# VectorE's order of work in the rotary turn of keys and queries, and the place of the query tables' load

## The edit

In the key stage VectorE now waits first for the rotary keys (krf), swaps both key tiles, multiplies both by their sines, then copies the values, and only then adds. In the query stage the swap and sine product of chunk k stand ahead of the sum of chunk k-1. On the SyncE queue the first two sets of query tables move ahead of the last key tables; the stores of keys and values follow those, and the sum of the fourth query chunk waits for these stores.

```diff
             side.tick(10)
-            dve.wait_ge(*ka.at(("kf", gt)))
             if v == 0:
 
+
+                dve.wait_ge(*ka.at(("krf", gt)))
+                dve.stream_shuffle(tmpf[3][64:96, :n], krf[64:96, :n], SWAP8).then_inc(*kd.inc(("rsh", gt)))
+                dve.wait_ge(*ka.at(("kf", gt)))
                 dve.stream_shuffle(tmpf[1][:, :n], tmpf[0][:, :n], SWAP16).then_inc(*kd.inc(("ksh", gt)))
                 dve.wait_ge(*rk_ld.at(gt))
+                dve.wait_ge(*kd.at(("rsh", gt)))
+                dve.tensor_tensor(tmpf[3][64:96, :n], tmpf[3][64:96, :n], rk[3][64:96, :n], ALU.mult).then_inc(*kd.inc(("rb", gt)))
                 dve.wait_ge(*kd.at(("ksh", gt)))
                 dve.tensor_tensor(tmpf[1][:, :n], tmpf[1][:, :n], rk[1][:, :n], ALU.mult).then_inc(*kd.inc(("kb", gt)))
+            dve.wait_ge(*km.at(("v", gt)))
+            nv = n // 128
+            pv = ps[bk.of[("v", gt)]][:, 0:n].rearrange("p (t g d) -> p t g d", t=nv, g=2)
+            if v:
+                dve.tensor_copy(vout[:, c0 // 128:c0 // 128 + nv, :].rearrange("p t (g d) -> p t g d", g=2), pv).then_inc(*kd.inc(("vo", gt)))
+            for g in range(2):
+                dve.tensor_copy(VG[:, k0 // 128:k0 // 128 + nv, 128 * g:128 * g + 64], pv[:, :, g, :]).then_inc(*kd.inc(("v", gt)))
+            if v == 0:
                 dve.wait_ge(*kp.at(("k", gt)))
                 dve.wait_ge(*kd.at(("kb", gt)))
                 dve.tensor_tensor(tmpf[1][:, :n], tmpf[1][:, :n], tmpf[2][:, :n], ALU.add).then_inc(*kd.inc(("kc", gt)))
-                dve.wait_ge(*ka.at(("krf", gt)))
-                dve.stream_shuffle(tmpf[3][64:96, :n], krf[64:96, :n], SWAP8).then_inc(*kd.inc(("rsh", gt)))
-                dve.wait_ge(*kd.at(("rsh", gt)))
-                dve.tensor_tensor(tmpf[3][64:96, :n], tmpf[3][64:96, :n], rk[3][64:96, :n], ALU.mult).then_inc(*kd.inc(("rb", gt)))
                 dve.wait_ge(*kp.at(("r", gt)))
...
-            dve.wait_ge(*km.at(("v", gt)))
-            nv = n // 128
-            pv = ps[bk.of[("v", gt)]][:, 0:n].rearrange("p (t g d) -> p t g d", t=nv, g=2)
...
         for bi, (gt, grp, lt, n, v) in enumerate(ATT_BLOCKS):
-            for c in range(4):
-                dve.wait_ge(*qac.at(("qf", gt, c)))
-                if v == 0:
-
-                    t = nsw[c % 2]
+            for k in range(5):
+                if k < 4 and v == 0:
+
+                    c, t = k, nsw[k % 2]
+                    dve.wait_ge(*qac.at(("qf", gt, c)))
+                    if c >= 2:
+                        dve.wait_ge(*qd.at(("QG", gt, c - 2)))
                     dve.stream_shuffle(t[:, :n], ntmp[c][:, :n], SWAP16).then_inc(*qd.inc(("sh", gt, c)))
                     dve.wait_ge(*rq_ld[LAT_NO[gt] % 2].at(gt))
                     dve.wait_ge(*qd.at(("sh", gt, c)))
                     dve.tensor_tensor(t[:, :n], t[:, :n], rq[LAT_NO[gt] % 2][1][:, :n], ALU.mult).then_inc(*qd.inc(("b", gt, c)))
+                if k and v == 0:
+                    c, t = k - 1, nsw[(k - 1) % 2]
+                    if bi == 0 and c == 3:
+
+                        dve.wait_ge(*o_st.at("all"))
                     dve.wait_ge(*qp.at(("q", gt, c)))
                     dve.wait_ge(*qd.at(("b", gt, c)))
                     dve.tensor_tensor(t[:, :n], ntmp[c][:, :n], t[:, :n], ALU.add).then_inc(*qd.inc(("c", gt, c)))
...
         rope_out(2048, 256)
-        rope_k(1536)
-        rope_out(2304, 256)
-        for gt, cn in ((2048, 0), (2304, 256)):
-            sp.wait_ge(*kd.at(("v", gt)))
-        sp.dma_start(out=nk_d, in_=kout[:]).then_inc(*o_st.inc("k", 16))
-        sp.dma_start(out=nckv_d, in_=ckvo[:]).then_inc(*o_st.inc("c", 16))
-        sp.dma_start(out=nv_d, in_=vout[:]).then_inc(*o_st.inc("all", 16))
 
         for no in (last_pp - 2, last_pp - 1):
             sp.wait_ge(*nt.at((jobs[no][0], 7)))
             sp.wait_ge(*x_st[no % 2].at(jobs[no][0]))
         for i in range(2):
             rope_q(LAT_BLOCKS[i][0])
+        rope_k(1536)
+        rope_out(2304, 256)
+        for gt, cn in ((2048, 0), (2304, 256)):
+            sp.wait_ge(*kd.at(("co", gt, 1)))
+        sp.dma_start(out=nk_d, in_=kout[:]).then_inc(*o_st.inc("k", 16))
+        sp.dma_start(out=nckv_d, in_=ckvo[:]).then_inc(*o_st.inc("c", 16))
+        sp.dma_start(out=nv_d, in_=vout[:]).then_inc(*o_st.inc("all", 16))
```

More of the change, by code:

```diff
@@ L1610, in dve_prog @@
                     dve.tensor_tensor(QG[grp][:, c, lt:lt + n], t[:, :n], qrs[:, c, :n], ALU.mult).then_inc(*qd.inc(("QG", gt, c)))
-                else:
+                if k and v:
+                    c = k - 1
+                    dve.wait_ge(*qac.at(("qf", gt, c)))
                     dve.wait_ge(*qac.at(("rs", gt, c // 2 * 2)))
```

## What the kernel has to compute

```python
def _rope_1d(x, pos):
    d = x.shape[-1]
    inv = ROPE_THETA ** (-jnp.arange(0, d, 2, dtype=jnp.float32) / d)
    ang = pos[:, None] * inv[None, :]
    cos = jnp.cos(ang)[:, None, :]
    sin = jnp.sin(ang)[:, None, :]
    xf = x.astype(jnp.float32)
    x1, x2 = xf[..., : d // 2], xf[..., d // 2:]
    return jnp.concatenate([x1 * cos - x2 * sin, x2 * cos + x1 * sin], axis=-1).astype(x.dtype)

def _attn_project(h, w_in, q_norm, k_norm, q_a_norm, w_q_b, kv_a_norm, pos):
    u = h @ w_in
    ...
    q = _rmsnorm(u[..., :o1].reshape(bsz, length, GQA_HEADS, GQA_HEAD_DIM), q_norm)
    k = _rmsnorm(u[..., o1:o2].reshape(bsz, length, GQA_KV_HEADS, GQA_HEAD_DIM), k_norm)
    v = u[..., o2:o3].reshape(bsz, length, GQA_KV_HEADS, GQA_HEAD_DIM)
    mq = (_rmsnorm(u[..., o3:o4], q_a_norm) @ w_q_b).reshape(bsz, length, MLA_HEADS, MLA_NOPE + MLA_ROPE)
    ...
    if pos is not None:
        q = _rope_2d(q, pos)
        k = _rope_2d(k, pos)
        mq = jnp.concatenate([mq[..., :MLA_NOPE], _rope_2d(mq[..., MLA_NOPE:], pos)], axis=-1)
        kr = _rope_2d(kr[:, :, None, :], pos)[:, :, 0, :]
    return q, k, v, mq, ckv, kr
```

## Baseline

| what | value |
|---|---|
| time, median of 3 runs | 2757.05 us (lowest 2756.38) |
| the profiled execution's own time | 2758.72 us |
| its span, slowest core | 2757.2 us (cores: 2743.3 to 2757.2) |
| TensorE (PE) busy | 2477.9 us, 90% |
| ScalarE (ACT) busy | 1385.5 us, 50% |
| VectorE (DVE) busy | 1148.4 us, 42% |
| GpSimd (POOL) busy | 178.0 us, 6% |
| keys and values stage | about 1142 to 1283 us of the span |
| queries stage | about 1283 to 1435 us of the span |

### Profiler output for the unedited kernel

The page is one execution under the profiler, slowest core; times in us unless marked ns, Lnnn a source line. Parts: engine busy times, 40 slices in busy tenths (PEclk is TensorE's granted clock), DMA queues, the critical chain, the costliest instruction groups (busy, mean ns, idle before and its releaser), DMA issues.

```text
span 2757.2 us, 40030 instructions; the slowest of 8 cores (2743.3 to 2757.2 us)
## 1 busy us (share of the span) xinstructions
PE 2477.9 (90%) x13592; PEld 1237.1 (45%) x13592; DVE 1148.4 (42%) x1796; ACT 1385.5 (50%) x1922; POOL 178.0 (6%) x253
## 2 busy tenths in 40 slices
PE   3799998899999999747769999999997999999995
PEld 1265554455555555423333333333333555555552
DVE  2521253554202520173655557666547452024204
ACT  2721364554113621354659999899955551133112
POOL 1000000011000000302320000000000000000000
PEclk9899999999999999968889999999998999999998
DMA  9254104499534652543100000000132564346532
GB/s 198 79 130 69 21 12 85 134 160 200 102 54 94 134 118 49 82 132 84 39 20 1 1 1 1 1 1 1 31 84 103 128 153 90 55 94 152 97 58 107
DMA packets 60322, 217.48 MB, mean 79 GB/s; under 512 B 6112, under 2 KB 26944, under 8 KB 55008
## 3 DMA queue, kind: packets, MB, share of 16 engines
q0 software_dynamic: 28496, 109.56, 24.3%
q1 hardware_dynamic: 31632, 105.37, 11.8%
HBM read 277.69 MB, written 43.06 MB: 116 GB/s over the span
## 4 chain that ended last, share of the span: by engine, by line
PE 77%; DVE 9%; DMA 5%; issue 4%; ACT 3%; POOL 1%; SPq 0%; DVEq 0%; ACTq 0%; POOLq 0%
PE psum L623 27%; PE psum L644 13%; PE psum L901 10%; PE psum L919 9%; PE psum L689 5%; PE psum L597 3%; PE psum L729 3%; DVE ntmp L1303 2%; PE psum L540 2%; DVE xblk L1306 2%; PE psum L674 2%; DMA awb<-ada_w 1%; DVE ntmp L1635 1%; DVE ntmp L1333 1%; PE psum L739 1%
## 5 line engine op out<-in xcount | busy, mean ns | idle before, releaser
L623 PE MATMUL psum<-HB,wgu 128*128 128x512 bf16 (+1 forms) x4224 | 768.9, 343 | 0.0
L1277 ACT ACTIVATE pT<-psum 128x1024 bf16<-128x1024 f32 (+1 forms) x608 | 560.1, 999 | 32.1 <-PE psum L901 27.2
L623 PEld LDWEIGHTS psum<-HB,wgu 128*128 128x128 bf16 x4224 | 411.3, 98 | 346.9
L1391 DVE TENSOR_TENSOR actb<-psum,tmpf 128x512 bf16<-128x512 f32 (+1 forms) x264 | 158.5, 601 | 669.1 <-PE psum L623 591.8
L1064 ACT ACTIVATE tmpf<-psum 128x512 f32<-128x512 f32 (+1 forms) x264 | 138.0, 523 | 412.8 <-PE psum L623 412.4
L1635 DVE RECIPROCAL ntmp<-psum 64x512 f32<-64x512 f32 x80 | 268.4, 3355 | 158.2 <-PE psum L919 157.4
L644 PE MATMUL psum<-actb,wdb 128*128 128x512 bf16 (+1 forms) x1716 | 310.2, 344 | 0.0
L644 PEld LDWEIGHTS psum<-actb,wdb 128*128 128x128 bf16 x1716 | 167.9, 98 | 141.2
L1073 ACT ACTIVATE HB<-psum 128x512 bf16<-128x512 f32 (+1 forms) x96 | 50.4, 525 | 320.9 <-PE psum L644 320.9
L1303 DVE SCALAR_TENSOR_TENSOR ntmp<-HB,Gcoef,nrs 128x512 f32<-128x512 bf16 (+1 forms) x168 | 111.8, 666 | 231.4 <-ACT nrs L986 203.0
L901 PE MATMUL psum<-HB,KM 96*128 96x512 bf16 (+1 forms) x608 | 176.9, 371 | 5.7 <-issue 4.2
(11 more groups left out here) (209 smaller groups left out, 2424.4 us busy)
## 6 DMA issues: line engine op xcount, KB each, us to landing
wgu<-wgu POOLq DMA_DIRECT2D x88, 512.0 KB, 7.0
x_scr<-xblk SPq DMA_DIRECT2D x12, 2048.0 KB, 9.5
xblk<-x_scr SPq DMA_DIRECT2D x12, 2048.0 KB, 11.7
wdb<-wdn POOLq DMA_DIRECT2D x26, 704.0 KB, 7.7
xblk<-x SPq DMA_DIRECT2D x8, 2048.0 KB, 10.2
awb<-ada_w POOLq DMA_DIRECT2D x24, 512.0 KB, 13.3
awbx<-ada_w POOLq DMA_DIRECT2D x24, 512.0 KB, 13.4
x_scr<-xblk SPq DMA_DIRECT2D x6, 1024.0 KB, 10.8
```

Source lines behind the costliest of these rows:

```text
L623: i = pe.matmul(ps[b][:, :n], wgu[s][:, kc, half * 128:(half + 1) * 128], HB[gi][:, kc, lt:lt + n], start=(kc == 0), stop=(kc == 7))
L1277: act.activation(pT[u % 4][:, :, :n], psum[:, b:b + 2, :n], AF.Exp, scale=0.125 if HEADS[j][0] == "g" else 96.0 ** -0.5).then_inc(*pe_x.in ...
L1391: dve.tensor_tensor(actb[:, hc, lt:lt + n], ps[bk.of[("u", l, hc, gt)]][:, :n], tmpf[t_i % 4][:, :n], ALU.mult).then_inc(*hid.inc((l, hc, ...
```

## Forecast, written ahead of the run

The prediction took VectorE's 17.27 us idle wait for late query tables as the large term, plus GpSimd round trips. Terms 15 + 6 + 3 - 1 = 23 us gave 2734 us, range 2725 to 2747.

## On the chip

Run time went down by 1.1%.

The changed kernel takes 2725.59 us (median of 4 runs, lowest 2724.09) against 2756.72 us for the kernel before in the same runs. The ratio is 0.9886 with a 95% interval of 0.9863 to 0.9908, so about 31 us are gone. The time lies inside the range that was given, at its lower edge. The profiled execution has a span of 2723.8 us on its slowest core, core 4; the rows of the changed kernel are of that core, those of the kernel before of core 0.

The account below looks back on a forecast made before the run.

Parts of the forecast that it names:

- The key stage: Key stage: value copies, 0.74 us a block, move off each block's end, ahead of the norm wait; about 3 us over six blocks.
- The tables' load: Before the first turned query: earlier query tables remove VectorE's 17.27 us idle; lost TensorE lead mostly absorbed later; counted 15 us.
- The query order: Query stage: swapping ahead hides the 1.30 us GpSimd round trip before 16 sums, 21 us; other waits remain; counted 6 us.
- The wait of the fourth chunk for the stores: Query stage: the fourth chunk now waits for the stores, a loss of at most a microsecond or two; counted 1 us.
- Everything behind only shifts earlier: Everything behind the changed stages: claimed only to start earlier, with no gain or loss counted.

## Looking back

### Why the direction and the range were right, and the terms were not

The forecast was 23 us less: 15 us from the earlier load of the query tables, 6 us from VectorE's new order for the queries, 3 us from its new order for the keys, less 1 us for a wait for the stores. Measured were 31.1 us less (2725.59 us; 2756.72 us before). Two waits of engines went away. VectorE no longer stands 17.27 us for the query tables, and with that the first query block takes 20.63 us in place of 34.97. TensorE no longer waits for a buffer in the key stage, which is 12 us shorter. The later query blocks are 7 us shorter, and attention gave 4 us back. That the forecast was 8 us short comes from the key stage above all. That the range held the time, with 0.6 us to spare at its lower bound, was in part luck: the key stage gained 9 us more than was counted and the tables' load 3 us less, and without the second error the time would have lain below the range.

**The key stage was mis-sized: 3 us forecast, 12.3 us measured.** The prediction counted the copies of the values by their own length, 0.74 us a block, moved off the block's end. But these copies free a PSUM buffer, the place where TensorE's products land, and TensorE's next rotary-key product waits for it. At the end of VectorE's queue they stood behind the wait for the key norm, so TensorE stood idle 3.91, 2.55, 3.41 and 2.29 us before four products in the last blocks, and some of what followed ran at about half speed (eight products of 512 columns in up to 3.55 us, against 1.89 us; the granted clock of the stretch was 0.85 and is 1.00 now). With only VectorE's key order changed the kernel took 2746.90 us in place of 2759.20, and these waits were gone but for one of 2.90 us. With only the value copies moved it took 2751.58 us. The rows for this stood in the trace of before: the length of an instruction was read where the wait of the engine behind it should have been.

**The tables' load was over-sized: 15 us forecast; about 6 us measured alone (2753.04 us in place of 2759.20, not clear of the noise), some 12 us beside the other two parts.** The prediction took the wait of 17.27 us for the tables as the gain, less a little for the lead that TensorE's projections won during it, and expected TensorE's idle time in the later blocks to absorb most of that lost lead. The wait did go, and with this part alone the later blocks grew by only 1.3 us. But the first block itself needs that lead: the first chunk's last product takes ScalarE's reciprocal root for the head norm, which is worked out from TensorE's sums, and these come behind the projections. The trace of before (core 0) has the root and the product that uses it:

```profile
1294.34 1.06 ACT L1247 ACTIVATE qrs<-qrs 128x1024 f32<-128x1024 f32 x1
...
1304.00 0.69 DVE L1610 TENSOR_TENSOR QG<-nsw,qrs 128x512 bf16<-128x512 f32 x1
```

The root was ready at 1295.40 us, so the tables could bring this product forward by 8.6 us at most. With the load alone moved, a wait of 7 to 9 us for the root stood there, and the first block was 9.0 us shorter. With all three parts the load is worth 13.1 us of the first block (33.75 us without it). For one thing, the root comes 8.1 us behind the first swap in every kernel whose value copies were moved, and 10.5 to 12.2 us behind it in the others, where TensorE's second query product waits for these copies. For another, VectorE now works on the second chunk meanwhile, and the wait that is left is 3.40 us. That is why the three parts gained more together, 31.1 us, than the 25.3 us of each alone. Taking the tables' part out of the changed kernel left 2739.24 us.

**The query order was sized well, for the wrong reason: 6 us forecast, 6.8 us measured with this part alone (2752.40 us in place of 2759.20).** The prediction said that swapping ahead hides the 1.30 us round trip to GpSimd before each of 16 sums, and that other waits then eat most of the 21 us. In truth the round trip was exchanged for a longer sum: 12 of the 16 sums last 1.75 us in place of 0.69, because GpSimd is at work on the next chunk. Of 21.1 us of waiting 12.7 us came back in this way. A chunk takes 4.12 us from swap to swap, where it took 4.22 (1304.62 to 1308.84 us). What remains is the last chunk of each block, whose sum finds GpSimd at rest and lasts 0.69 us. With the cosine products done by VectorE itself, all 16 sums took 0.68 us and the kernel 2720.43 us, which shows that GpSimd's work was what held them.

**The wait of the fourth chunk for the stores, one or two us forecast, costs nothing:** its sum starts right behind the product before it, without a pause.

**"Everything behind only shifts earlier" was wrong by 4 us.** From the first score to the end the changed kernel takes 1323.34 us in place of 1319.30. About 2.4 of these are lost at the start of attention: ScalarE's tenth exponential ends 15.24 us behind the first score in place of 12.81 (medians over the cores). Where the rest is lost isn't shown. The busy time by stretch shows TensorE's granted clock there (behind the five engines' busy times), first the changed kernel (core 4), with the scores' start in its first row:

```profile
1399.00:1409.00 10.00, 6.48 (x19) 2.28 (x18) 0.84 (x4) 5.14 (x7) 2.55 (x2) 0.67 0.09 23
1409.00:1419.00 10.00, 9.80 (x43) 3.41 (x41) 3.36 (x1) 9.33 (x11) 0.00 (x0) 0.98 0.00 1
```

and the kernel before (core 0):

```profile
1436.00:1446.00 10.00, 8.16 (x33) 2.70 (x34) 0.65 (x3) 7.85 (x10) 2.55 (x2) 0.93 0.08 21
1446.00:1456.00 10.00, 9.83 (x43) 3.42 (x43) 4.04 (x2) 9.83 (x11) 0.00 (x0) 1.00 0.00 1
```

A granted clock of 0.67 is a mixture of the two levels, 1.2 and 2.4 GHz. TensorE's time line of the changed kernel (core 4) has the score products:

```profile
1399.55 1.02 PE L901 MATMUL psum<-QG,KG 128*128 128x512 bf16 x4 [0.32 <-DVE HB L1581]
1403.77 1.01 PE L901 MATMUL psum<-QG,KG 128*128 128x512 bf16 x2 [3.20 <-ACT pT L1277]
...
1409.96 0.59 PE L901 MATMUL psum<-QG,KG 128*128 128x512 bf16 x2
```

The first scores run at the higher level; behind an idle time of 3.20 us pairs of products take 1.01 us, and 0.59 us again only from about 1409.5 us on. In the kernel before, on this core, the first scores ran at the lower level, and from 1439.51 us on pairs took 0.59 us. The Trainium skill, page "TensorE: Matmul & The Clock Gate", Part 1, says that the throttled state is the default and activity releases it; these rows agree. From 5 to 10 us behind the first score the granted clock is 0.52 on six of the changed kernel's cores and 0.74 or 0.75 on the other two; before it was 1.00 on four and about 0.70 on four. No run isolated this, and it may depend on where in time the scores begin: the kernel with the query order alone takes as long from the first score on (1323.52 us), the one with the tables' load alone doesn't (1319.69 us), and the one with the key order alone lies between (1321.41 us).

### What to carry to other kernels

An instruction that frees a buffer should be weighed by who waits for the buffer, not by its own length: 0.74 us of copies at the end of an in-order queue held another engine for 2 to 4 us before four products of the last blocks. Before a long wait is counted as gain, look for the next thing that isn't ready behind it; here a wait of 7 to 9 us for a norm was hidden in the 17 us, and the trace of before showed when that norm was ready. And work that is moved to overlap with another engine has to be looked at again: see whether the instruction itself became longer.

### What the runs showed of the hardware

VectorE and GpSimd got in each other's way. In the changed kernel GpSimd's product of the third chunk (time line, core 4) runs into the sum of the second chunk, which starts at 1279.74 us and lasts 1.76 us:

```profile
1279.24 1.72 POOL L1833 TENSOR_TENSOR ntmp<-ntmp,rq 128x512 f32<-128x512 f32 x1 [5.70 <-DVE nsw L1605]
```

The product ends at 1280.96 us, the sum at 1281.50 us, 0.54 us later; the sum's own cosine product had ended 6 us before it, so it wasn't waiting for data. An fp32 product of the same size took GpSimd 1.26 us in the key stage of before, where it began at 1242.12 us beside a VectorE swap, which took 0.74 us where 0.72 us is usual; the sine product that followed on VectorE took 0.98 us in place of 0.69. Here GpSimd's product takes 1.72 us, and it begins 0.10 us behind the start of a sine product of VectorE's (1279.14 us). In the query stage of before it was the same (1.71 us, started at 1305.54 us, the sine product at 1305.44 us), so some 0.45 us of the round trip of 1.30 us was, by this estimate (1.71 less 1.26 us), such a wait already. So operations of VectorE with two inputs and GpSimd's products seem to wait for each other to finish, and the swap, with one input, doesn't. The Trainium skill, page "SBUF — State Buffer", section "SBUF: two separate sides", says so: GpSimd shares a port pair with VectorE instructions that have two SBUF inputs, as an exclusive lock for the whole instruction, and the other blocks. The traces agree: a sum takes 1.75 us with GpSimd at work and 0.69 us without, and with the cosine products moved to VectorE all 16 sums took 0.68 us.
